# Turning attention heads four or two at a time, and scores on two row tiles and two banks

### What is the reference?

```python
def diff_attention(q, k, v, ..., cos, sin):
    q = partial_rope(q.reshape(b, seq, 2 * DIFF_HEADS, DIFF_QK), cos, sin, DIFF_ROT)   # 8 x 32
    k = partial_rope(k.reshape(b, seq, 2 * DIFF_HEADS, DIFF_QK), cos, sin, DIFF_ROT)
    q1, q2 = q[:, :, 0::2], q[:, :, 1::2]
    k1, k2 = k[:, :, 0::2], k[:, :, 1::2]
    ...
    def block(i):                                       # 128 queries
        s1 = einsum('bqhd,bkhd->bhqk', q_block(q1, i), k1) * scale
        s2 = einsum('bqhd,bkhd->bhqk', q_block(q2, i), k2) * scale
        p = softmax(where(mask, s1, NEG_INF)) - lam * softmax(where(mask, s2, NEG_INF))
        return einsum('bhqk,bkhd->bqhd', p, v)
    return rms_norm(sweep_query_blocks(block, seq), subln_g) * (1.0 - lam_init)

def forgetting_attention(q, k, v, f_logit, f_bias):     # 4 heads of 64
    cum = cumsum(log_sigmoid(f_logit + f_bias), axis=1)
    ...
        sc = einsum('bqhd,bkhd->bhqk', q_block(q, i), k) * scale
        sc = sc + cum_q - cum_k                         # then mask, softmax, values
```

### Which lines change?

The columns of the projection weights for difference attention's queries and keys (and for forgetting attention's) are put in another order when the weights are packed, so that 128 neighbouring columns hold four heads (two heads). One transpose then turns a strip of 128 columns, and a head lies on 32 of the 128 partitions (64 of the 128). Queries go to one bank and one copy by ScalarE, keys to another and one copy by VectorE; difference attention's keys are turned right after its queries, one weight chunk sooner. Difference attention's scores alternate between two banks, and the two heads of a step lie on different partitions; where a bank holds four heads, a second pair starts after the first has ended. The first forgetting unit spreads its four heads over two banks.

```diff
+        for n in ("dq", "dk"):
+            cols[n] = cols[n].reshape(D, 4, 2, 32).transpose(0, 2, 1, 3).reshape(D, 256)
+        for n in ("fq", "fk"):
+            cols[n] = cols[n].reshape(D, 2, 2, 64).transpose(0, 2, 1, 3).reshape(D, 256)
...
+    def strips_pe(self, t, c, S, tag, src, bank, ready, free):
+        for w in c.need(ready, free):
+            t.wait_ge(*w)
+        for s in range(2):
+            for tt in range(2):
+                m = t.transpose(self.bank[bank][:, s * T + tt * 128:s * T + tt * 128 + 128],
+                                src(tt)[:, s * 128:(s + 1) * 128], self.ident)
+        m.then_inc(*c.tick((S, tag, "tp")))
+    def strips_act(self, a, c, S, tag, dst, bank, free=None):
+        for w in c.need((S, tag, "tp"), free):
+            a.wait_ge(*w)
+        a.activation(dst[:, 0:2 * T], self.bank[bank][:, :], ACT.Copy).then_inc(*c.tick((S, tag, "ev")))
+    def strips_dve(self, v, c, S, tag, dst, bank, free=None):
+        for w in c.need((S, tag, "tp"), free):
+            v.wait_ge(*w)
+        v.tensor_copy(dst[:, 0:2 * T], self.bank[bank][:, :]).then_inc(*c.tick((S, tag, "ev")))
...
-            per, nt, dv = 512 // nk, nk // 128, unit["dv"]
+            per, nt, dv = unit.get("per", 512 // nk), nk // 128, unit["dv"]
...
+            def score(t, out, h, last):
+                p0, p1, at = place(h)
+                return t.matmul(out, qT_[p0:p1, at + tt * 128:at + tt * 128 + 128], kT_[p0:p1, at:at + nk],
+                                start=False, stop=last)
+            def paired(t, c, banks, heads):
+                per = 512 // nk
+                for j0 in range(0, per, 2):
+                    for b in range(2):
+                        t.matmul(banks[b][:, j0 * nk:(j0 + 2) * nk], self.identr, bc(self.maskr[:, m + 256 - nk:m + 256], 1, 2),
+                                 start=True, stop=False)
+                    for w in c.need(c.last) if j0 else ():
+                        t.wait_ge(*w)
+                    for j in (j0, j0 + 1):
+                        for b in range(2):
+                            x = score(t, banks[b][:, j * nk:(j + 1) * nk], heads[b * per + j], j == j0 + 1)
+                    if j0 + 2 < per:
+                        x.then_inc(*c.tick())
+                return x
...
-            units.append(unit(tt, list(hs), R["o_diff"], 128, kT, qT, 96, 128, scale=32 ** -0.5, lam=self.lam[:, 2:3],
-                              ready=[self.heads(S, "dq", 8), self.heads(S, "dk", 8)],
+            units.append(unit(tt, list(hs), R["o_diff"], 128, kT, qT,
+                              lambda h: (32 * (h // 2), 32 * (h // 2) + 32, h % 2 * T), scale=32 ** -0.5, lam=self.lam[:, 2:3],
+                              ready=[(S, "dq", "ev"), (S, "dk", "ev")],
...
-            units.append(unit(tt, list(range(4)), R["o_fox"], 384, fkT, fqT, 0, 64, scale=0.125, shift=cum[tt], fox=True,
+            units.append(unit(tt, list(range(4)), R["o_fox"], 384, fkT, fqT,
+                              lambda h: (64 * (h // 2), 64 * (h // 2) + 64, h % 2 * T), per=2, scale=0.125, shift=cum[tt], fox=True,
...
             if i == 2:
-                self.heads_pe(t, c, S, "dq", lambda tt, h: col(tt, "dq")[:, h * 32:(h + 1) * 32], 8, 32, (S, "roped"),
-                              (4, 5, 6, 7), x)
-            if i == 3:
-                self.heads_pe(t, c, S, "dk", lambda tt, h: col(tt, "dk")[:, h * 32:(h + 1) * 32], 8, 32, (S, "roped"),
-                              (4, 5, 6, 7), self.heads(S, "dq", 8))
+                self.strips_pe(t, c, S, "dq", lambda tt: col(tt, "dq"), 4, (S, "roped"), x)
+                self.strips_pe(t, c, S, "dk", lambda tt: col(tt, "dk"), 5, (S, "roped"), None)
...
-            self.heads_pe(t, c, S, "fq", lambda tt, h: col(tt, "fq")[:, h * 64:(h + 1) * 64], 4, 64, ev(wi_a, 1),
-                          (6, 7), ev(wi_b, 1))
-            self.heads_pe(t, c, S, "fk", lambda tt, h: col(tt, "fk")[:, h * 64:(h + 1) * 64], 4, 64, ev(wi_b, 0),
-                          (6, 7), self.heads(S, "fq", 4))
+            self.strips_pe(t, c, S, "fq", lambda tt: col(tt, "fq"), 6, ev(wi_a, 1), ev(wi_b, 1)[0:1])
+            self.strips_pe(t, c, S, "fk", lambda tt: col(tt, "fk"), 7, ev(wi_b, 0), ev(wi_b, 1)[1:2])
```

More of the change, by code:

```diff
@@ L915, in attention_pe @@
                 if "banked" in unit:
-                    m = unit["banked"](t, [self.bank[b] for b in PAIRS[u % 2]], unit["heads"])
+                    m = unit["banked"](t, c, [self.bank[b] for b in PAIRS[u % 2]], unit["heads"])
                 for j in range(H if "scores" in unit else 0):
@@ L956, in attention_dve @@
             H, nk = len(unit["heads"]), unit["nk"]
-            per, nt, dv, scale = 512 // nk, nk // 128, unit["dv"], unit["scale"]
+            per, nt, dv, scale = unit.get("per", 512 // nk), nk // 128, unit["dv"], unit["scale"]
             c0 = 96 + 80 * (u % 2)
@@ L1026, in attention_act @@
             H, nk, scale = len(unit["heads"]), unit["nk"], unit["scale"]
-            per, nt = 512 // nk, nk // 128
+            per, nt = unit.get("per", 512 // nk), nk // 128
             c0 = 96 + 80 * (u % 2)
@@ L1281, in mixer_rooms @@
              "qT": self.room(at + 4096, 8 * T), "kT": self.room(at + 6144, 8 * T),
-             "fqT": self.room(at + 8192, 4 * T), "fkT": self.room(at + 9216, 4 * T), "y": self.room(at + 8192, D, 2)}
+             "fqT": self.room(at + 8192, 2 * T), "fkT": self.room(at + 9216, 2 * T), "y": self.room(at + 8192, D, 2)}
         R["rt"] = [R["att"][1][:, 0:512], R["att"][1][:, 512:1024]]
@@ L1299, in mixer_units, with unit @@
         cum = [self.st[:, 8:12], self.st[:, 12:16]]
-        def unit(tt, heads, out, m, kT_, qT_, p0, p1, **kw):
+        def unit(tt, heads, out, m, kT_, qT_, place, **kw):
             nk = 128 * (tt + 1)
@@ L1304, in unit @@
             h0, ng = heads[0] // two, len(heads) // two
+            def score(t, out, h, last):
[16 more added lines that the diff above has]
+                return x
             def scores(t, out, h, last):
                 fox = kw.get("fox")
-                m = t.matmul(out, qT_[p0:p1, h * T + tt * 128:h * T + tt * 128 + 128], kT_[p0:p1, h * T:h * T + nk],
-                             start=False, stop=last and not fox)
+                m = score(t, out, h, last and not fox)
                 if fox:
@@ L1315, in scores @@
                 return m
-            return dict(tt=tt, heads=heads, nk=nk, nb=len(heads) * (tt + 1) // 4, dv=64, scores=scores,
-                        mask=self.maskr[:, m + 256 - nk:m + 256], out=out[tt][:, h0 * 64:(h0 + ng) * 64], **kw)
+            return dict(tt=tt, heads=heads, nk=nk, nb=len(heads) * (tt + 1) // 4, dv=64,
+                        **({"banked": paired} if "lam" in kw else {"scores": scores}), mask=self.maskr[:, m + 256 - nk:m + 256], out=out[tt][:, h0 * 64:(h0 + ng) * 64], **kw)
         def vals(src, h0, two=1):
@@ L1322, in mixer_units @@
         for tt, hs in ((0, range(8)), (1, range(4)), (1, range(4, 8))):
-            units.append(unit(tt, list(hs), R["o_diff"], 128, kT, qT, 96, 128, scale=32 ** -0.5, lam=self.lam[:, 2:3],
-                              ready=[self.heads(S, "dq", 8), self.heads(S, "dk", 8)],
+            units.append(unit(tt, list(hs), R["o_diff"], 128, kT, qT,
+                              lambda h: (32 * (h // 2), 32 * (h // 2) + 32, h % 2 * T), scale=32 ** -0.5, lam=self.lam[:, 2:3],
+                              ready=[(S, "dq", "ev"), (S, "dk", "ev")],
                               v=vals(lambda k: col(k, "dv"), hs[0] // 2, 2)))
         for tt in (0, 1):
-            units.append(unit(tt, list(range(4)), R["o_fox"], 384, fkT, fqT, 0, 64, scale=0.125, shift=cum[tt], fox=True,
-                              ready=[self.heads(S, "fq", 4), self.heads(S, "fk", 4), (S, "cum"), (S, "lb")],
+            units.append(unit(tt, list(range(4)), R["o_fox"], 384, fkT, fqT,
+                              lambda h: (64 * (h // 2), 64 * (h // 2) + 64, h % 2 * T), per=2, scale=0.125, shift=cum[tt], fox=True,
+                              ready=[(S, "fq", "ev"), (S, "fk", "ev"), (S, "cum"), (S, "lb")],
                               v=vals(lambda k: col(k, "fv"), 0)))
         for tt, hs in ((0, range(8)), (1, range(4)), (1, range(4, 8))):
-            units.append(unit(tt, list(hs), R["o_mla"], 128, kT, qT, 0, 96, scale=96 ** -0.5,
+            units.append(unit(tt, list(hs), R["o_mla"], 128, kT, qT, lambda h: (0, 96, h * T), scale=96 ** -0.5,
                               ready=[self.heads(S, "hq", 8), self.heads(S, "hk", 8)],
@@ L1380, in mixer_pe @@
             if i == 2:
-                self.heads_pe(t, c, S, "dq", lambda tt, h: col(tt, "dq")[:, h * 32:(h + 1) * 32], 8, 32, (S, "roped"),
-                              (4, 5, 6, 7), x)
-            if i == 3:
-                self.heads_pe(t, c, S, "dk", lambda tt, h: col(tt, "dk")[:, h * 32:(h + 1) * 32], 8, 32, (S, "roped"),
-                              (4, 5, 6, 7), self.heads(S, "dq", 8))
```

(35 more changed lines are left out.)

### Where does the old version spend its time?

One profiled execution on the slowest core, in us unless ns is written; L12 is line 12 of the kernel. 1 busy time (PEld: TensorE's weight loads), 2 busy tenths in 40 slices (PEclk: granted clock), 3 DMA queues, 4 the chain that ended last, 5 costly groups with the idle time before them and its releaser, 6 DMA issues.

```text
span 2251.1 us, 32506 instructions
## 1 busy us (share of the span) xinstructions
PE 2131.1 (95%) x12234; PEld 1855.9 (82%) x12234; DVE 1547.9 (69%) x2172; ACT 1237.7 (55%) x1985; POOL 50.0 (2%) x64
## 2 busy tenths in 40 slices
PE   7988999998988999989999998999999999889999
PEld 5777888876777788868999887789999997779998
DVE  7457999996557999985654757456666666655665
ACT  4454777764544777764444565544445444554443
POOL 0000000000000000010000000000000001000000
PEclk9999999998998999999999999999999999999999
DMA  6122999992224999975555452445565555133553
GB/s 240 64 76 96 354 360 361 364 355 98 86 78 143 366 360 358 361 292 169 168 187 188 157 182 95 149 131 176 184 194 177 180 187 197 66 121 131 187 186 114
DMA packets 124215, 446.81 MB, mean 198 GB/s; under 512 B 14320, under 2 KB 15472, under 8 KB 123120
## 3 DMA queue, kind: packets, MB, share of 16 engines
q1 hardware_dynamic: 124048, 444.61, 56.6%
HBM read 443.51 MB, written 1.05 MB: 197 GB/s over the span
## 4 chain that ended last, share of the span: by engine, by line
PE 49%; DVE 2%; ACT 2%; issue 1%; DMA 0%; POOL 0%; SPq 0%; DVEq 0%; ACTq 0%
PE bank L677 8%; PE bank L679 8%; PE bank L678 8%; PE bank L635 4%; PE bank L1074 4%; PE bank L1075 4%; PE bank L1076 4%; PE bank L636 4%; PE bank L637 4%; PE bank L2604 1%; PE bank L2586 1%; PE bank L947 1%; DMA scr<-in_alibi 0%; DVE lo L598 0%; ACT scr L3247 0%
## 5 line engine op out<-in xcount | busy, mean ns | idle before, releaser
L598 DVE TENSOR_TENSOR lo<-stage,hi 128x1024 fp32r<-128x1024 f32 (+1 forms) x834 | 969.6, 1205 | 252.4 <-ACT hi L586 225.3
L586 ACT ACTIVATE hi<-stage 128x1024 fp32r<-128x1024 f32 (+1 forms) x834 | 830.5, 1040 | 223.1 <-PE bank L637 88.5
L677 PE MATMUL bank<-thi,hi 128*128 128x256 f32 x1504 | 427.6, 284 | 5.1 <-DVE tlo L753 3.1
L679 PE MATMUL bank<-thi,lo 128*128 128x256 f32 x1504 | 426.2, 283 | 0.0
L678 PE MATMUL bank<-tlo,hi 128*128 128x256 f32 x1504 | 426.2, 283 | 0.0
L677 PEld LDWEIGHTS bank<-thi,hi 128*128 128x128 f32 x1504 | 289.1, 192 | 8.0 <-issue 6.5
L678 PEld LDWEIGHTS bank<-tlo,hi 128*128 128x128 f32 x1504 | 289.2, 192 | 1.4
L679 PEld LDWEIGHTS bank<-thi,lo 128*128 128x128 f32 x1504 | 289.1, 192 | 0.0
L635 PE MATMUL bank<-hi,thi 128*128 128x512 f32 (+3 forms) x656 | 261.2, 398 | 20.5 <-DVE tlo L753 7.5
L637 PE MATMUL bank<-hi,tlo 128*128 128x512 f32 (+3 forms) x656 | 254.4, 388 | 0.0
L636 PE MATMUL bank<-lo,thi 128*128 128x512 f32 (+3 forms) x656 | 254.3, 388 | 0.0
(11 more groups left out here) (369 smaller groups left out, 2748.2 us busy)
## 6 DMA issues: line engine op xcount, KB each, us to landing
stage<-in_exp SPq DMA_DIRECT2D x384, 512.0 KB, 5.3
stage<-in_ffn SPq DMA_DIRECT2D x264, 512.0 KB, 4.3
stage<-in_wi_a SPq DMA_DIRECT2D x16, 512.0 KB, 6.4
stage<-in_wi_b SPq DMA_DIRECT2D x16, 512.0 KB, 4.3
stage<-in_mem_wkv SPq DMA_DIRECT2D x16, 512.0 KB, 4.9
stage<-in_xwq SPq DMA_DIRECT2D x16, 512.0 KB, 4.0
stage<-in_xwo SPq DMA_DIRECT2D x16, 512.0 KB, 4.4
stage<-in_ssd_xbc SPq DMA_DIRECT2D x12, 512.0 KB, 4.1
```

Source lines behind the costliest of these rows:

```text
L586: a.activation(self.hi[i % NR][:, x:y], self.stage[(2 * i + p) % (2 * NS)][:, :y - x], ACT.Copy).then_inc(*c.tick(("hi", i, p), sem="hi"))
L598: v.tensor_tensor(self.lo[i % NR][:, x:y], self.stage[(2 * i + p) % (2 * NS)][:, :y - x], self.hi[i % NR][:, x:y].bitcast(F32), ALU.subtra ...
L677: t.matmul(out, hi[:, ws], self.thi[:, xs], start=(k == 0), stop=False)
L679: m = t.matmul(out, lo[:, ws], self.thi[:, xs], start=False, stop=(k == 7))
```

### How fast was the old version?

| | |
|---|---|
| Time, median of 3 runs (lowest, highest) | 2252.26 us (2251.03, 2264.34) |
| Span of the profiled execution, first to last instruction | 2251.1 us |
| TensorE matmul busy | 2131.1 us, 95% of the span |
| TensorE weight load busy | 1855.9 us, 82% |
| VectorE busy | 1547.9 us, 69% |
| ScalarE busy | 1237.7 us, 55% |
| Mean granted TensorE clock | 0.970 |

### What was predicted before the run?

TensorE was taken to bound both mixers; 5.2 us of transposes and waits plus 1.0 us of scores made 6.2 us per mixer, 12.4 us for both, less 1.4 us for later waits: 11 us, so 2241 us, range 2231 to 2251.

### Did it help?

New time over old: 0.9884, so faster.

The changed kernel takes 2226.61 us, the median of four runs (2222.77 to 2235.79); the kernel before takes 2254.41 us, the median of four runs (2251.03 to 2264.34). The ratio is 0.9884, 95% interval 0.9851 to 0.9916: 1.2% faster, some 26 us (27.8 us between the two medians), where 11 us were forecast. The span of the profiled execution fell from 2251.1 to 2224.5 us.

The account below looks back on a forecast made before the run.

Parts of the forecast that it names:

- TensorE bounds the mixers, so its time reaches the end: Both mixers: TensorE sets the end, so a microsecond off its queue reaches it unless a later VectorE or ScalarE wait intervenes.
- later waits: Both mixers: 1.4 us taken off the 12.4 us sum for waits further on, leaving 11 us.
- Transposes and their waits, 5.2 us a mixer: Query and key transposes: 24 fewer give 3.2 us, the eviction wait 0.87 us, forgetting heads 1.1 us per mixer.
- "I count about half": 32-row scores, 6.8 us per mixer: full overlap would save 3.4 us; 1.7 us counted, less 0.7 us, gives 1.0 us.
- "The clock: I count nothing": After two score units TensorE's half clock costs 3.2 us in that mixer; shorter scores might keep or lose that, so nothing counted.
- The strongest way to the other side: Half clock after all six difference units, some 1.7 us each, and self wait eating the overlap: about 2256 us; no chance given.

### Why was the prediction wrong?

The main cause of the measured outcome is the pairing of the 32-row scores (two at a time, on different row tiles and in different banks), which the prediction priced at 2 us over both mixers and which is worth about 16 us: with each bank's scores issued by themselves again, and all else as changed, the kernel took 2242.73 us in place of 2226.22 us. About 8 us of that are the scores themselves, and about 8 us the clock that TensorE is granted behind them.

**TensorE bounds the mixers, so its time reaches the end: right.** From the first mixer's first score mask to the query projection behind its first forgetting unit TensorE was busy for 59.4 of 61.7 us before and for 48.8 of 51.2 us after. For later waits the prediction took off 1.4 us, and that was about right: one new wait of 0.65 us appeared in each mixer, 1.3 us in all (it is counted in the next item).

**Transposes and their waits, 5.2 us a mixer: right, a little high.** The queries' and keys' transposes of difference attention gave 0.87 us and 2.78 us (the wait for a copy ahead of the first mask included), those of forgetting attention 0.97 us, 4.6 us in all. The prediction took 0.134 us for each of 24 transposes that go, a busy time with half-clock stretches in it; at full clock they follow each other every 0.11 us. The last of the three figures is 1.6 us less the new wait of 0.65 us, which the longer transposes had covered: by the kernel's code the next values need VectorE's copy of the turned probabilities, which ends at 75.6 us, just before they start (the profile puts the wait down to a small ScalarE instruction that ends at 75.7 us). Transposing every strip as often as heads were transposed before cost 5.8 us over both mixers, and the clock stayed at 1.0 in the stretches behind.

**"I count about half" of the scores' overlap, less 0.7 us for additional masks and a wait of TensorE on itself, so 1.0 us a mixer: failed.** Two row tiles overlap fully at 256 columns and nearly so at 128. A 256-column score went from 0.26 to 0.13 us, a 128-column one from 0.14 to 0.08 us, and the three difference units of a mixer from 8.76 to 5.32 us with the additional masks and that wait paid: 3.4 us a mixer. With the same alternating banks but all scores on partitions 0 to 31, a 256-column score took 0.24 us, so it is the row tiles that overlap and not the banks. The Trainium skill's page "TensorE: Matmul & The Clock Gate" (Part 3) says that matmuls on different row groups run side by side in the array and gives 3.07 times for four of them; the trace agrees, with 2.0 times for two at 256 columns.

**"The clock: I count nothing": failed, and this was the largest miss.** The prediction had seen the clock at half after two difference units, priced it at 3.2 us in that mixer, and left it out because it might stay. It did not see the further fall around the first forgetting unit, which makes 13.6 us at half in that mixer and not 6.4 us, and most of it did not stay. Over the two stretches from the first mask to the query projection behind the first forgetting unit the kernel before spent about 30 us at half clock (1.2 GHz), the changed kernel 6.5 us in each of two traces. Of the 19.5 us by which these stretches shrank, 6.9 us are the scores and 1.9 us the forgetting heads' transposes; the 10.7 us that are left, a remainder, are put down to the clock; they are close to half of the 23.5 us that are no longer spent at half speed. Together with the 7.3 us of difference attention's transposes this makes 26.8 us, against 26.6 us between the two spans.

What goes with the fall was tried in several ways. Three kernels had the 32-row scores one after the other (the one before, one bank at a time, and all on the same rows) and spent 30, 24 and 21 us of these stretches at half. Three traces with pairs, one of them with the transposes repeated, spent 6.5, 6.5 and 0 us. And with every score on all 128 rows, one after the other, the clock never fell there, not even when each was issued twice and the units took 11.7 us a mixer, longer than before the change. So in this kernel most of the half-clock time came with 32-row scores issued one after the other, and none with longer ones on all rows: the time spent in the scores does not do it by itself. Apart from the pairs, each of these figures is from one trace with two mixers. Whether the idle rows bring the clock down, or that 32-row scores follow each other more slowly (0.24 to 0.26 us at 256 columns, against 0.19 us on all rows), no run separates. The Trainium skill's page "TensorE: Matmul & The Clock Gate" (Part 1) ties the clock to how busy TensorE has lately been; here TensorE was 96% busy by the records in the stretches where it fell, so the profile's busy share does not show it.

**The strongest way to the other side,** half clock after all six difference units and a time of 2256 us, named the clock, with the wrong sign: with pairs it stayed up more often, not less.

What stays open, besides the cause of the falls: how the clock's part divides between the difference units and the first forgetting unit behind them, whose four heads were also spread over two banks. That was not undone by itself, but it does not keep the clock up alone: with it in place and the 32-row scores one bank at a time, 17 of the 24 us at half lay around that unit, as 17 of 30 us did before. Open too are differences of some microseconds between runs of one kernel, where the half-clock stretches of other stages lie differently from trace to trace. By the mean clock the whole execution had about 135 us at half before and 125 and 116 us in the two traces after, 10 and 19 us less, while the two stretches had 23.5 us less; elsewhere the time at half rose.

### What carries over to other kernels?

Where a run of matmuls uses few rows of the array, look at the granted clock of the stretch behind it, not at the busy share: what a lower clock costs there can be as much as the matmuls themselves, and it is paid by whatever comes next. Put such matmuls on different row tiles in pairs (and different banks), and price the overlap as nearly full (2.0 times at 256 columns and 1.7 times at 128 here); their own overlap gave 7 us and the clock about 11 us more. A transpose costs the same for 32 columns as for 128, so count transposes, not columns.

### What did the runs show of the hardware that was not expected?

A float32 score that uses 32 rows, alone on its row tile, follows the one before it more slowly than the same score on all 128 rows does: 0.24 us against 0.19 us for 256 columns with banks alternating. The Trainium skill's page "TensorE: Matmul & The Clock Gate" (Why this matters for your kernels) says that a single matmul on 32 rows takes the same time as one on 128. For one matmul the traces agree to 6% (a mean duration of 387 ns on 32 rows and 379 ns on 128 with banks alternating, and 400 ns in the kernel before, at 256 columns); the difference is in how closely they follow each other.

With all rows in use the serial scores were within a quarter of the pairs' time (6.50 against 5.32 us a mixer) and kept the clock at 1.0 in both mixers, so the whole kernel was no slower than with pairs (2222.38 us, a ratio of 0.9867 to the kernel before, where the pairs had 0.9875, with intervals that overlap). A form of that which computes the reference, with zeros in the other heads' rows, was not tried.

The clock also rose from half to full while TensorE did nothing but transposes: in the kernel that repeats them it ran 32 in a row from 38.04 to 43.18 us, at a granted clock of 0.57 until 41.7 us and of 1.00 from 42.0 us on.
